# Gate blocks of a gated recurrence kernel: own-token eviction ahead of the taps, sigmoid table moved forward, a weight rounding between two sigmoids, norm columns made on TensorE

## The diff under test

Four edits, all about the gate blocks.

1. VectorE, blocks 0 and 1: `scaled(2b+5)` and the eviction `quarter(b+1)` stand ahead of `taps(2b+4)`.
2. ScalarE: the sigmoid table is loaded at the start of each block, ahead of `first_tap(2b+3)`.
3. ScalarE: the `high_part` that stood there is issued between the sigmoid R and the sigmoid I of the block's second tile; POOL's `low_part` of the same entry moves behind both `gated_input`s.
4. The norm columns are made on TensorE: eight float32 matmuls with a 128-column piece of `rstd_b` as the stationary operand and one column of the identity as the moving one, between the X slabs 2 and 3, into `mix[1]`, and a 128x8 copy on VectorE. In VectorE's list `lower_bounds()` comes up behind `taps(0)`, and `scaled(2)` ahead of the columns.

```diff
--- before.py
+++ after.py
@@ -218,7 +218,7 @@
 
         x_high, x_low, x_squared = sems("x_high x_low x_squared")
         squares_added, square_sums_done = sems("squares_added square_sums_done")
-        rstd_log, rstd_ready, rstd_diag, rstd_cols_ready = sems("rstd_log rstd_ready rstd_diag rstd_cols_ready")
+        rstd_log, rstd_ready, rstd_cols_done, rstd_cols_ready = sems("rstd_log rstd_ready rstd_cols_done rstd_cols_ready")
 
         piece_high, piece_low_pool, piece_low_dve = sems("piece_high piece_low_pool piece_low_dve")
         w_high, w_low_pool, w_low_dve, prod_done = sems("w_high w_low_pool w_low_dve prod_done")
@@ -435,9 +435,9 @@
                 low_part(4)
                 e = 5
                 for b in range(NB):
-                    low_part(e); e += 1
                     gated_input(2 * b)
                     gated_input(2 * b + 1)
+                    low_part(e); e += 1
                     if b < NB - 1:
                         conv_low(2 * b + 2)
                     cut(2 * b)
@@ -518,11 +518,13 @@
                         act.wait_ge(gates_done, 4 * (i // 2))
                     A(xch[i % 2][:], xc(i)[:], ACT.Copy).then_inc(xc_high, 1)
 
-                def lru_gates(i):
+                def lru_gates(i, high_between=False):
                     act.wait_ge(gates_done, 2 * i + 1)
                     if i >= 2:
                         act.wait_ge(own_scanned, i - 1)
                     A(R[i % 2][:], mix[0][:], ACT.Sigmoid, bias=col(par, BA, i)).then_inc(r_ready, 1)
+                    if high_between:
+                        high_part()
                     act.wait_ge(gates_done, 2 * i + 2)
                     A(I[i % 2][:], mix[1][:], ACT.Sigmoid, bias=col(par, BX, i)).then_inc(i_ready, 1)
                     act.wait_ge(r_ready, i + 1)
@@ -626,12 +628,11 @@
 
                 for b in range(NB):
                     last = b == NB - 1
+                    table(SIGMOID)
                     if not last:
                         first_tap(2 * b + 3)
-                        high_part()
-                    table(SIGMOID)
                     lru_gates(2 * b)
-                    lru_gates(2 * b + 1)
+                    lru_gates(2 * b + 1, not last)
                     if not last:
                         conv_high(2 * b + 2)
                         conv_high(2 * b + 3)
@@ -828,12 +829,8 @@
 
                 def token_columns():
 
-                    dve.wait_ge(rstd_ready, 2)
-                    dve.wait_ge(pool_step, 4)
-                    TT(chunks(GT0), chunks(rstd_b), ident[:].unsqueeze(1).to_broadcast([P, KD, P]),
-                       ALU.mult).then_inc(rstd_diag, 1)
-                    dve.wait_ge(rstd_diag, 1)
-                    V_.tensor_reduce(rst[:], chunks(GT0), mybir.AxisListType.X, ALU.add).then_inc(rstd_cols_ready, 1)
+                    dve.wait_ge(rstd_cols_done, 1)
+                    V_.tensor_copy(rst[:], mix[1][:, 0:KD]).then_inc(rstd_cols_ready, 1)
 
                 def values(m):
                     p, ab = divmod(m, 2)
@@ -931,13 +928,13 @@
                 exp_operands()
                 scaled(0)
                 taps(0)
+                lower_bounds()
                 scaled(1)
                 taps(1)
+                scaled(2)
                 token_columns()
-                lower_bounds()
+                taps(2)
                 conv_low(1)
-                scaled(2)
-                taps(2)
                 scaled(3)
                 quarter(0)
                 taps(3)
@@ -957,10 +954,10 @@
                         lru_scan(2 * b)
                         lru_scan(2 * b + 1)
                         if b < NB - 2:
-                            taps(2 * b + 4)
                             scaled(2 * b + 5)
                         quarter(b + 1)
                         if b < NB - 2:
+                            taps(2 * b + 4)
                             taps(2 * b + 5)
                         else:
                             values(1)
@@ -1187,6 +1184,13 @@
                         ins = M(mix[1][:, t], ones1[:], ssum[:, t], start=True, stop=True)
                     ins.then_inc(square_sums_done, 1)
 
+                def rstd_columns():
+
+                    pe.wait_ge(rstd_ready, 2)
+                    for c in range(KD):
+                        ins = M(mix[1][:, c:c + 1], rstd_b[:, c_[c]], ident[:, 0:1], start=True, stop=True)
+                    ins.then_inc(rstd_cols_done, 1)
+
                 def slab(name, i):
 
                     g, n = JOB[name, i], PAIR[name, i // 2]
@@ -1299,6 +1303,8 @@
                 for b in range(NB):
                     if b < NB - 1:
                         slab("X", 2 * b + 2)
+                        if b == 0:
+                            rstd_columns()
                         slab("X", 2 * b + 3)
                     else:
                         values(0)
```

## The program it belongs to

```python
u = rmsnorm(h, pre_norm_w)
p = einsum('bsd,de->bse', u, w_in)
lru_x, lru_gate, q, f_raw, v, hgrn_gate = split(p, ...)      # 1024 columns each
xc = causal_depthwise_conv(lru_x, conv_w, conv_b)            # 4 taps over time
# rg_lru: 4 blocks of 256 channels
r = sigmoid(xc @ w_a + b_a);  i = sigmoid(xc @ w_x + b_x)
log_a = -8 * r * softplus(-lam);  a = exp(log_a)
u = sqrt(-expm1(2 * log_a)) * (i * xc)
h_t = a_t * h_{t-1} + u_t                                    # scan over time
y_lru = h * silu(lru_gate)
# hgrn2: f = lb + (1 - lb) * sigmoid(f_raw), 8 heads, chunked linear attention with decay
y_hgrn = rmsnorm(o) * silu(hgrn_gate)
y = concat(y_lru, y_hgrn) @ w_out
h = h + rmsnorm(y, post_norm_w)
```

## Baseline

| | |
|---|---|
| median of 3 runs | 459.44 us (459.04 to 459.6) |
| profiled execution | 459.17 us, span 457.4 us on core 7 |
| spans of the cores | 451.9 to 457.4 us |
| mean granted TensorE clock | 0.964 to 0.981; core 7: 0.969 |
| busy on core 7 | TensorE 423.4 us (93%), VectorE 253.4, ScalarE 245.1, POOL 201.2 |

### One profiled run, no edit

How to read it: one execution, slowest core, us unless ns; L and a number is a source line. 1 busy time by engine, 2 the same in 40 slices (tenths; PEclk the granted TensorE clock), 3 DMA queues, 4 the chain that set the end, 5 groups by cost and what they waited for, 6 DMA issues and landing times.

```text
span 457.4 us, 5768 instructions; the slowest of 8 cores (451.9 to 457.4 us)
## 1 busy us (share of the span) xinstructions
PE 423.4 (93%) x2436; PEld 371.5 (81%) x2436; DVE 253.4 (55%) x222; ACT 245.1 (54%) x224; POOL 201.2 (44%) x110
## 2 busy tenths in 40 slices
PE   4999979997999699999979999999999999995895
PEld 3787868885788599988969988999888999994684
DVE  0698886479269737406634114511254176899952
ACT  1884427964692687379366215714256554667131
POOL 2204376484558446954645540434505223009600
PEclk9989998999899899999989999999999999999898
DMA  6952221202302030430201450220502205927001
GB/s 121 289 192 92 92 93 29 111 1 92 139 0 92 26 113 1 165 112 1 92 1 14 171 185 0 92 94 2 181 2 93 92 1 182 285 109 252 1 0 46
DMA packets 7608, 41.83 MB, mean 91 GB/s; under 512 B 1184, under 2 KB 1696, under 8 KB 4128
## 3 DMA queue, kind: packets, MB, share of 16 engines
q1 hardware_dynamic: 7440, 41.47, 27.3%
q10 hardware_dynamic: 144, 0.00, 0.0%
HBM read 40.95 MB, written 0.52 MB: 91 GB/s over the span
## 4 chain that ended last, share of the span: by engine, by line
PE 50%; DVE 22%; ACT 13%; issue 8%; DMA 3%; POOL 2%; SPq 1%; DVEq 0%; ACTq 0%; POOLq 0%
PE prod L1210 17%; PE prod L1200 12%; PE mix L1252 8%; DVE HS L816 6%; PE mix L1210 5%; DVE XC L800 4%; PE prod L1392 4%; DMA I<-xT 3%; DVE WOl L1103 2%; PE mix L1277 2%; DVE HS L911 2%; POOL I L419 2%; ACT R L536 1%; ACT mix L538 1%; ACT hi L506 1%
## 5 line engine op out<-in xcount | busy, mean ns | idle before, releaser
L379 POOL TENSOR_TENSOR lo<-raw,hi 128x2048 fp32r<-128x2048 f32 x14 | 66.9, 4783 | 82.2 <-ACT hi L506 82.2
L1200 PE MATMUL prod<-xh,hi 128*128 128x512 f32 x208 | 81.5, 392 | 0.0
L1200 PE MATMUL prod<-xh,lo 128*128 128x512 f32 x208 | 81.2, 390 | 0.0
L1200 PE MATMUL prod<-xl,hi 128*128 128x512 f32 x208 | 81.2, 390 | 0.0
L1210 PE MATMUL prod<-hi,xh 128*128 128x256 f32 x256 | 73.8, 288 | 0.0
L1210 PE MATMUL prod<-hi,xl 128*128 128x256 f32 x256 | 72.9, 285 | 0.0
L1210 PE MATMUL prod<-lo,xh 128*128 128x256 f32 x256 | 72.8, 284 | 0.0
L506 ACT ACTIVATE hi<-raw 128x2048 fp32r<-128x2048 f32 x23 | 43.8, 1905 | 31.5 <-PE prod L1210 16.9
L1210 PEld LDWEIGHTS prod<-hi,xh 128*128 128x128 f32 x256 | 49.7, 194 | 0.1
L1210 PEld LDWEIGHTS prod<-hi,xl 128*128 128x128 f32 x256 | 49.7, 194 | 0.0
L1210 PEld LDWEIGHTS prod<-lo,xh 128*128 128x128 f32 x256 | 49.6, 194 | 0.0
(11 more groups left out here) (222 smaller groups left out, 878.7 us busy)
## 6 DMA issues: line engine op xcount, KB each, us to landing
raw<-pairs SPq DMA_DIRECT2D x23, 1024.0 KB, 5.0
WO<-w_out SPq DMA_DIRECT2D x4, 2048.0 KB, 10.6
raw<-gates SPq DMA_DIRECT2D x4, 512.0 KB, 5.8
XC<-xT SPq DMA_DIRECT2D x3, 512.0 KB, 13.3
I<-xT SPq DMA_DIRECT2D x2, 512.0 KB, 11.1
raw<-pairs SPq DMA_DIRECT2D x2, 256.0 KB, 9.4
R<-xT SPq DMA_DIRECT2D x2, 256.0 KB, 9.7
R<-xT SPq DMA_DIRECT2D x1, 512.0 KB, 10.5
```

The source lines that it names most:

```text
L379: TT(lo[s][:], pair_view(raw[e % RAWS]), hi[s][:], ALU.subtract).then_inc(w_low_pool, 1)
L1200: ins = M(bank(g)[:, half * HALF:(half + 1) * HALF], w[:, i % 2, k], u[:, half, k], start=(first and k == 0), stop=(last and k == KD - 1))
```

## On the chip

The kernel now needs 2.9% less time.

The changed kernel took 446.04 us in the median of three runs (445.74 to 446.22), the kernel before 459.35. The ratio is 0.971 (95% interval 0.9691 to 0.9729): 13.3 us less, where 13.5 to a time of 445.7 us had been forecast. The profiled execution took 445.74 us, span 444.0 us on core 6.

The account below looks back on a forecast made before the run. TensorE bounds the kernel, with five waits at the gate matmuls. Waits 9.7, overlap 0.8 and low clock 5.1, less columns 1.7 and block 3 0.4, give 13.5 us off 459.17: 445.7 us, range 444.3 to 450.8.

Parts of the forecast that it names:

- What bounds the kernel: TensorE at the gate matmuls (L1252): five waits, together 9.7 us, all of which go.
- The waits' own clock and overlap: Behind TensorE's waits: 5.1 us of low clock in blocks 0 to 2 and 0.8 us of lost matmul overlap are regained.
- The columns: Block 0, TensorE: eight added f32 matmuls cost 1.7 us (1.1 to 1.8), all on the path.
- The lower bounds: Block 0, VectorE: moved behind taps(0), at 45.7 us, they take 1.5 us if POOL is not in their way.
- the dearer case: Block 0, VectorE: lower bounds that meet POOL cost 3.9 us instead of 1.5, and still do not reach TensorE.
- The eviction: Blocks 1 and 2, VectorE: it comes 3.9 us sooner, and both 1.4 us waits go.
- The sigmoid: Blocks 1 and 2, ScalarE: R starts as its gate matmuls end, both 2.1 us waits go; I(2b+1) comes 0.3 us late.
- VectorE's chain carries the block: Blocks 1 and 2: VectorE's 34.4 us fit TensorE's 35.6 us by 1.2 us; rival that they do not, 0.13.
- The feared wait of conv_low for two POOL instructions: Blocks, VectorE: if conv_low waits for both POOL instructions, the square factor comes 0.9 us late.
- Block 3: The third rounding's later DMA delays R(6); 0.4 us charged (0 to 0.6).
- All later work moves along: Behind the gate blocks: all work hangs on the end of the gate matmuls, the 3.3 us QO wait moving along.
- the rival named slower: Whole span: denser TensorE is granted less clock; at 0.92 throughout, about 21 us longer matmuls and 467 us; chance 0.04.

Follow-up runs that it names:

- three versions: Changed kernel, 446.04 us; it with the eight column matmuls as transposes of one row, 445.87 us; it with the columns made on VectorE, 445.81 us.
- an experiment: Changed kernel with norm columns made on VectorE behind scaled(2) and ScalarE's rounding of the first quarter's weights ahead of conv_high(1): 445.26 us, ratio 0.9726.
- the eviction and the sigmoid edit: Kernel before with scaled and eviction ahead of taps: 450.02 us; with table forward and rounding between R and I: 452.06 us; with both: 448.56 us.
- the block 0 edit: Kernel before with columns on TensorE, lower bounds behind taps(0) and scaled(2) sooner, loops as before: 458.13 us, ratio 0.9977.

## Looking back

### Why the prediction was right, step by step

**What bounds the kernel: right.** Five waits of TensorE, 9.7 us, all at one line; all but 0.2 us are gone and the time fell by 13.3 us. One line of the waits was misread: the 2.1 us that the view puts down to POOL's rounding (L291) were a second wait for the sigmoid R. Those matmuls wait for `r_ready` in both blocks and for nothing that this rounding makes, and both ended at the same moment (R at 155.67 us, POOL's at 155.69). The term in the sum is the same.

**The waits' own clock and overlap: right in kind, sized for the slowest cores.** The forecast counted 1.7 us for block 0 and for each of blocks 1 and 2. On cores 6 and 7 that is what happened; the other six cores had the low clock behind only one of the two later waits. Their stretch was 158.0 to 158.6 us, that of cores 6 and 7 160.2 and 160.6. As the slowest core sets the time and that was core 7, the term held; with the more common clock it would have been 1.6 us less. On core 7 before against core 6 after the stretch fell by 14.6 us (160.6 to 146.0); in the medians of the cores it fell by 12.8. The 14.6 are 1.1 more than the sum: block 0 gave 3.4 us where 2.9 were forecast, as X slabs 2 and 3 of core 7 had run at a clock of 0.96 and taken 22.4 us instead of 21.8, which the sum did not count; blocks 1 and 2 gave 5.7 us each instead of 5.5, and block 3 cost 0.1 instead of 0.4.

**The columns: the price was right, its worth was not.** 1.7 us forecast, 1.70 measured. The prediction held that their whole price is on the path. It is there, but three versions that cost TensorE 1.7, 0.6 and nothing end within 0.3 us of each other, as POOL's low part of the first quarter's weights ends just ahead of where TensorE asks for it, and VectorE's conv_low(1) not long before.

**The lower bounds: right in effect, one instruction off.** They took 3.7 us (44.26 to 47.93 us), not 1.5. It was not a tensor_scalar that met POOL but the last one, L783, with two SBUF inputs, at 2.24 us. The 2.1 us reached no one, as forecast for the dearer case. By the Trainium skill's GPSIMD Engine Reference, section Specifications, POOL contends with VectorE instructions that have two SBUF inputs, and the trace agrees: L783, L897 (3.00 us) and, in an experiment, L834 (2.60). The 4.60 us of L777 in the kernel before are another case, as it is a tensor_scalar with one SBUF input that ended with POOL's L379 beside it (55.05 to 59.64 us); which mode it ran in no row tells.

**The eviction: right.** It comes as its matmuls end (0.16 us of waiting).

**The sigmoid: right in blocks 0 to 2.** R starts as its gate matmuls end, I of the second tile 0.1 to 0.2 us after its own.

**VectorE's chain carries the block: right, with half the margin.** 1.2 us forecast, 0.6 measured. The term that was short is the low part (2.10 us instead of 1.3), which meets POOL's gated input. The feared wait of conv_low for two POOL instructions did not come: VectorE took its turn between them (L897 3.00 us, POOL's second one 3.4 us), and the square factor was on time.

**Block 3: 0.4 us charged, 0.1 us measured** on the slowest core (a wait of 0.2 us), 0.3 in the medians of the cores and 1.7 on core 0, which lies outside the 0 to 0.6 of the forecast but did not set the time.

**All later work moves along: right in order, not quite in time.** From the last gate matmul to the last matmul the slowest core took 253.7 us instead of 251.6, 2.1 us that were not forecast, at a clock of 0.81 over the output products. It is the mechanism of the rival named slower, over some 19 us instead of the whole span, and it came in other executions of either order too. Against it the slab 2 of the slowest core started 1.2 us sooner (38.6 us instead of 39.8), for the load of x. So 14.6 + 1.2 - 2.1 - 0.3 at the very end is the 13.4 us between the two spans, 457.4 and 444.0. That the time fell within 0.3 us of the forecast is therefore luck in part: the mechanism was right, but 2.3 us more than forecast in front of the last part and 2.4 us less in it and behind it cancelled.

**Additivity** was not forecast. The edits share one chain (scaled, first tap, rounding, table, sigmoid), and the experiments show both sides of it: the eviction and the sigmoid edit overlap (8.0 and 6.2 us alone, 9.6 together), the block 0 edit needs the sigmoid edits (1.8 us in block 0 alone, 3.4 on top of them and the eviction edit).

### What to carry to other kernels

Price a stall with what follows it: here each took its own length, 0.16 us of lost overlap and, behind most of the longer ones (2.1 us and up), 1.7 us of low clock, and in block 0 the low clock hid a late sigmoid that came out once it was gone. When edits move instructions of one chain, their values do not add, in either direction; run each alone before one is dropped. And when a stall is removed, look for the chains that end just behind it, as taking more work off the path is worth nothing until all of them are shorter.

### What the runs showed of the hardware that was not expected

- Eight f32 matmuls with 128 stationary columns and one moving column take 1.70 us (0.21 each); eight transposes of a 1x128 row take 0.58 us (0.07 each).
- A 128x8 tensor_tensor on VectorE lasted 2.24 us beside a POOL instruction; a conv_low that met POOL's low part, with POOL's own conv_low queued behind that, got its turn between the two, and POOL's took 3.41 us instead of 2.40.
- TensorE without a single wait took 23.6 us for an X slab pair on some cores instead of 21.9, in the kernel before too, at a granted clock of 0.90, and the output products ran at 0.81 on four cores of one execution and at 1.00 on all in another. The first adds 2.0 us to a block (3.9 to a stretch where it came in two), the second 2.4 us to the last part.
